# The convolution module of a two-layer encoder: block-product matrices kept, layouts changed through DRAM, contiguous writes

## The chip, the cores and the metric

The kernel runs on the 8 NeuronCores of one Trainium2 chip. Each core takes one of the 8 batch elements and runs the same program; no data passes between cores. The time is device microseconds of the slowest core. Engines are named as in the profile: PE (TensorE matmuls), DVE (VectorE), ACT (ScalarE), POOL (GpSimd), SP (SyncE, here only a DMA queue). SPq, ACTq and POOLq are the queues on which these engines issue DMAs.

## The reference

Two layers over 2064 tokens (16 meta tokens and 2048), 1024 channels. Only the first layer's mixer is touched by the change:

```python
def mixer_ab(x, w_in, b_in, conv_w, conv_b, n_g, n_b, pool_w, pool_scale, w_out, b_out):
    h = x @ w_in + b_in                                   # (B, L, 1536)
    a_val, a_gate, u_b = jnp.split(h, [D_A, 2 * D_A], axis=-1)   # 512 each
    a = a_val * jax.nn.sigmoid(a_gate)
    a = dwconv(a, conv_w, conv_b)                         # depthwise, 31 taps
    a = jax.nn.silu(layer_norm(a, n_g, n_b))
    p = multiscale_pool(u_b.reshape(bsz, length, N_POOL, POOL_C))   # windows 2, 4, 8, 16
    p = jnp.einsum("blgc,gcd->blgd", p, pool_w).reshape(bsz, length, D_B) * pool_scale
    return jnp.concatenate([a, p], axis=-1) @ w_out + b_out
# layer 0: h = LN(alpha*h + mixer_ab(h)); h = LN(alpha*h + conv_glu(h)); layer 1 alike, with a short gated conv
```

## The kernel before, in words

Channels lie on the 128 partitions, tokens along the free axis, in two halves h=0 and h=1 of 1032 tokens, each of three tiles of 344. `hb` is the bf16 copy of the stream that matmuls read, `hr` the f32 residual; `hr` starts as x (`load_hr`) and is scaled by alpha with `b_out` added (`scale_hr`, 48 pieces of 128x344) before the mixer's output is added to it. Weights come in groups of 512 KB through four slots, `ringA`; a group is fetched when the group three places ahead of it is first used, which needs PE to have left its slot. All these weight DMAs stand on POOL's queue in order. `ringB` is used as scratch (`ac32`) in the mixer.

The program is written as one list of operations; each engine executes its own in the order of that list and waits on semaphores for what it reads. LayerNorm work is deferred: `ln_chain(base=, per=)` puts the steps of its tiles behind a number of PE units (`S.pe_unit()`) counted from the place where it is called, and an operation that touches the same buffers forces them out earlier.

The mixer's stages, in program order: `p_in` h=0 (gate and value projections, four groups j of 128 channels, three tiles each, then tanh and identity on ACT and one GLU product on DVE), `p_u` h=0 (two weight groups, then twelve pool units), `p_conv` h=0, LayerNorm of the conv output (`p_lna`), `p_in` h=1, `p_conv` h=1, `p_lna` h=1, then `out` h=0, `u` h=1, `out` h=1, each `out` followed by the main LayerNorm of its half, and then the first feed-forward layer (FFN).

The 31-tap convolution runs on PE as a block product: four time phases q times 32 channels on the partitions, 16 channel groups g, nine 128x128 matrices each (`NB`=9) made of `mask` and the tap table `wtab`. `build_mx` makes the nine matrices of one group in one instruction of 1152 elements, alternately on POOL and DVE, into four buffers `mxs` in turn; so each half makes all 16 groups again. The phase layout is made by DMA: for each j, 16 small SBUF-to-SBUF DMAs of 32 partitions (L773) take `abuf` to `xq`, and after the convolution four more per group g (L825) take the result from a `tf` slot (there are four) back to `ac32`. These 256 DMAs stand on SP's queue. The GLU product (L762) writes `abuf` with the time steps of a phase apart, and the LayerNorm's silu (L886) writes its bf16 output with a step of four elements.

## Time and profile before

| | us |
|---|---|
| median of three runs | 1683.89 |
| the profiled execution, whole | 1684.23 |
| its span on the slowest core (core 1) | 1682.7 |
| PE busy in the span | 1469.3 |
| DVE, ACT, POOL busy | 1040.3, 815.1, 242.2 |

The cores' spans lie between 1674.7 and 1682.7 us. Times in the rows below are microseconds from the span's start, on core 1.

### The profile page before, as it was taken

Reading aid. Unit: us, or ns where it says so; the run is one execution under the profiler, and the core shown is the slowest. Engines: PE = TensorE matmul, PEld = TensorE weight load, DVE = VectorE, ACT = ScalarE, POOL = GpSimd, SP = SyncE. Lnnn points to the kernel's source line nnn. Section 1 sums busy time; section 2 is a strip of 40 time slices with the busy share of each in tenths; the row PEclk is TensorE's granted clock in tenths of the full one; section 3 lists DMA queues with packets and bytes.
Section 4 is the critical chain, followed back from the end, with each engine's and each line's share of the span. In section 5 each row is a group of like instructions: output and inputs, shape, how many; then the busy total and the mean of one; then the engine's idle time right before and its main releaser. Section 6 shows DMA issues by size and latency. Waiting matters only on the chain.

```text
span 1682.7 us, 26233 instructions; the slowest of 8 cores (1674.7 to 1682.7 us)
## 1 busy us (share of the span) xinstructions
PE 1469.3 (87%) x9948; PEld 971.7 (58%) x9948; DVE 1040.3 (62%) x1784; ACT 815.1 (48%) x1387; POOL 242.2 (14%) x377
## 2 busy tenths in 40 slices
PE   2377564777999999999999899889999999999996
PEld 1245343445666666666666566556666666666666
DVE  0426572749778722877624884895778722877747
ACT  0133452564877602877403441442777602776435
POOL 3206442001111100111100000000111100211100
PEclk9779776989999999999999999999999999999998
DMA  9481312304544444444453334334344544566512
GB/s 146 88 225 33 62 44 53 63 13 69 84 71 76 68 70 65 65 74 76 75 79 63 61 58 68 60 55 76 63 73 77 83 69 65 83 123 126 93 41 68
DMA packets 85097, 126.40 MB, mean 75 GB/s; under 512 B 7920, under 2 KB 47728, under 8 KB 84976
## 3 DMA queue, kind: packets, MB, share of 16 engines
q0 software_dynamic: 58688, 100.88, 37.7%
q1 hardware_dynamic: 20048, 15.41, 3.4%
q10 hardware_dynamic: 6240, 8.45, 1.8%
q8 instruction: 82, 1.34, 0.3%
q14 instruction: 39, 0.32, 0.1%
HBM read 210.78 MB, written 8.39 MB: 130 GB/s over the span
## 4 chain that ended last, share of the span: by engine, by line
PE 67%; DVE 16%; ACT 4%; SPq 4%; issue 3%; DMA 2%; ACTq 2%; POOL 1%; DVEq 0%; POOLq 0%
PE ps L512 39%; PE ps L1001 14%; PE ps L519 5%; SPq L825 4%; PE ps L1079 3%; PE ps L559 2%; DMA arena<-ttab 2%; PE ps L561 2%; DVE hr L590 2%; DVE hr L586 2%; DVE ps L575 2%; ACTq L713 2%; DVE zz L540 1%; DVE cb L902 1%; DVE arena L1155 1%
## 5 line engine op out<-in xcount | busy, mean ns | idle before, releaser
L512 PE MATMUL ps<-hb,ringA 128*128 128x344 bf16 (+9 forms) x5952 | 897.6, 313 | 106.8 <-ACT tf L755 34.8
L512 PEld LDWEIGHTS ps<-hb,ringA 128*128 128x128 bf16 x5952 | 586.8, 99 | 412.8 <-issue 116.6
L1001 PE MATMUL ps<-arena,ringB 128*128 128x344 bf16 (+3 forms) x1584 | 232.4, 309 | 0.0
L469 POOL DMA_DIRECT2D ringA<-wA x140 | 100.4, 718 | 848.3 <-PE ps L512 674.3
L663 ACT ACTIVATE hb<-hr,PT 128x344 bf16<-128x344 f32 (+4 forms) x144 | 96.7, 672 | 249.1 <-DVE hr L590 247.8
L938 ACT ACTIVATE gb<-ps,PT 128x344 bf16<-128x344 f32 (+3 forms) x264 | 144.7, 548 | 124.3 <-PE ps L512 124.2
L1001 PEld LDWEIGHTS ps<-arena,ringB 128*128 128x128 bf16 x1584 | 153.3, 97 | 78.6
L538 ACT ACTIVATE zz<-hr 128x344 bf16<-128x344 f32 (+8 forms) x200 | 85.8, 471 | 133.7 <-DVE hr L692 52.2
L1008 DVE TENSOR_TENSOR hr<-ps,hr 128x344 f32<-128x344 f32 (+3 forms) x72 | 37.2, 517 | 176.6 <-PE ps L1001 176.6
L902 DVE SCALAR_TENSOR_TENSOR cb<-gb,PT,cb 128x1031 f32<-128x1031 bf16 (+3 forms) x60 | 77.7, 1295 | 75.8 <-ACT cb L942 75.6
L519 PE MATMUL ps<-arena,ringA 128*128 128x344 bf16 (+2 forms) x768 | 115.8, 312 | 5.2 <-ACT tf L821 4.4
L942 ACT ACTIVATE cb<-ps,DT,PT 128x344 f32<-128x344 f32 (+2 forms) x180 | 115.4, 641 | 7.7 <-DVE arena L966 0.4
L559 PE MATMUL ps<-zz,ones 128*128 128x344 bf16 (+8 forms) x224 | 43.1, 340 | 66.5 <-ACT zz L538 35.7
L519 PEld LDWEIGHTS ps<-arena,ringA 128*128 128x128 bf16 x768 | 75.1, 98 | 44.9 <-issue 6.4
L590 DVE TENSOR_TENSOR hr<-hr,ps 128x344 f32<-128x344 f32 (+8 forms) x200 | 98.7, 493 | 0.1
L586 DVE TENSOR_TENSOR hr<-hr,ps 128x344 f32<-128x344 f32 (+8 forms) x200 | 98.2, 491 | 0.3
L966 DVE SCALAR_TENSOR_TENSOR arena<-ps,PT,cb 128x344 bf16<-128x344 f32 (+2 forms) x180 | 95.5, 570 | 2.5 <-PE ps L512 2.3
L567 DVE TENSOR_TENSOR st<-ps,st 128x344 f32<-128x344 f32 (+8 forms) x31 | 15.7, 505 | 102.8 <-ACT st L566 102.8
L905 DVE SCALAR_TENSOR_TENSOR cb<-gb,PT,cb 128x1031 f32<-128x1031 bf16 (+3 forms) x60 | 77.7, 1295 | 2.1
L575 DVE RECIPROCAL ps<-st 128x344 f32<-128x344 f32 (+8 forms) x31 | 69.3, 2236 | 10.8 <-ACT st L571 10.7
L666 DVE TENSOR_SCALAR hr<-hr,DT 128x344 f32<-128x344 f32 (+4 forms) x144 | 66.2, 460 | 7.6 <-ACT hb L663 7.4
L559 PEld LDWEIGHTS ps<-zz,ones 128*128 128x128 bf16 x224 | 22.1, 105 | 84.3 <-issue 73.0
(94 smaller groups left out, 1397.0 us busy)
## 6 DMA issues: line engine op xcount, KB each, us to landing
ringA<-wA POOLq DMA_DIRECT2D x140, 512.0 KB, 5.7
ringB<-wB POOLq DMA_DIRECT2D x27, 704.0 KB, 6.9
hr<-xT ACTq DMA_DIRECT2D x6, 1376.0 KB, 23.7
ringB<-tf SPq DMA_DIRECT2D x128, 32.2 KB, 1.9
outT<-hr SPq DMA_DIRECT2D x2, 1376.0 KB, 6.5
hb<-wB POOLq DMA_DIRECT2D x10, 256.0 KB, 6.7
arena<-arena SPq DMA_DIRECT2D x128, 16.6 KB, 3.4
hb<-xT POOLq DMA_DIRECT2D x8, 262.0 KB, 12.5
```

Of the source, the lines that this page charges most:

```text
L469: S.op("pool", lambda e, s=s, g=g: e.dma_start(out=ringA[:, s], in_=wA[g], max_dma_last_dim=4096), writes=[("rA", s)], dma=("dA", s))
L512: inst = pe.matmul(bk[:, 0:b - a], wslot[:, kc, c0:c0 + 128], hb[:, kc, a:b], start=(kc == 0), stop=(kc == 7))
L519: inst = pe.matmul(bk[:, 0:n], wslot[:, kc, c0:c0 + 128], src(kc, sa, n), start=(kc == 0), stop=(kc == nk - 1))
L559: inst = pe.matmul(bm[:, 0:n], ones[:, :], zbv[:, zo + c, 0:n], start=(c == 0), stop=(c == nch - 1))
L575: S.op("dve", lambda e: e.reciprocal(out=bm[:, 0:n], in_=st_a), reads=[ka_], writes=[km])
L586: S.op("dve", lambda e: e.tensor_tensor(out=src(c), in0=src(c), in1=v(bm[:, 0:n]), op=ALU.mult), reads=keys[c] + [km] + xr, writes=keys[c])
L590: S.op("dve", lambda e: e.tensor_tensor(out=src(c), in0=src(c), in1=v(be[:, 0:n]), op=ALU.add), reads=keys[c] + [ke] + xr, writes=keys[c])
L663: S.op("act", lambda e: e.activation(out=hb[:, c, a:b], in_=hr[:, c, a:b], func=AF.Identity, bias=pcol(bname, li * 8 + c), scale=pcol(gnam ...
L938: S.op("act", lambda e, i=i, a=a, n=n: e.activation(out=gb[:, a - lo + 1:a - lo + 1 + n], in_=ps[i][:, 0:n], func=AF.Identity, bias=pcol(" ...
L942: S.op("act", lambda e, i=i, oa=oa, no=no: e.activation(out=cb[:, oa - lo:oa - lo + no], in_=ps[i][:, 0:no], func=AF.Identity, bias=dcol(" ...
L966: S.op("dve", lambda e, i=i, a=a, n=n: e.scalar_tensor_tensor(out=hid[:, j, a - lo:a - lo + n], in0=ps[3 + i][:, 0:n], scalar=pcol("ffn_b_ ...
L1001: inst = pe.matmul(bk[:, 0:n], wslot[:, kc, :], hid[:, kc, a - lo:a - lo + n], start=(kc == 0), stop=(kc == NFC - 1))
```

## The change

- The 16 x 9 matrices are made once, on DVE, after the small constants and ahead of everything else there, and kept: for the first 128 in the bytes of the second half of `hr` (`mx_run`), for the last 16 in `cb2`. `mask` is now the first DMA on POOL's queue.
- The second half of `hr` can so be loaded only after the convolution of h=1; `load_hr` moves from ACT's queue to POOL's, the first half behind the weights that `p_in` j=1 asks for, the second half at the end of `p_conv` h=1. `scale_hr` moves from POOL to DVE (first half, two pieces behind each pool unit of `p_u` h=0) and ACT (second half, behind each pool unit of `p_u` h=1). POOL is left with DMA issues and a few small operations.
- `abuf` goes to `xq` through DRAM (`xd`): one write and four reads per j. The convolution's result goes to `ac32` through DRAM (`cd`): one write per g, and one read (`fetch`) three groups later.
- GLU and silu write contiguously and read with steps.
- `ln_chain` bases: 4 instead of 1 for `p_lna`, 13 instead of 10 for the main LayerNorm of h=0.

```diff
+    xd = nc.dram_tensor("xd", [2, 4, 128, PH, XQ], BF16, kind="Internal").ap()
+    cd = nc.dram_tensor("cd", [2, 16, 128, HB_T], F32, kind="Internal").ap()
-    mxs = [cbflat[:, i * MXE:(i + 1) * MXE] for i in range(3)] + [gbflat[:, 0:MXE]]
+    def mx_run(b0, n):
+        if b0 < 128:
+            return hr[:, b0 // 16, HT:T].bitcast(BF16)[:, (b0 % 16) * 128:(b0 % 16 + n) * 128]
+        return cbflat[:, (b0 - 128) * 128:(b0 - 128 + n) * 128]
...
+    def scale_hr(eng):
+        t, c = scale_todo.pop(0)
+        if eng == "act":
+            S.op("act", lambda e: e.activation(out=hr[:, c, a:b], in_=hr[:, c, a:b], func=AF.Identity,
+                                               bias=pcol("b_out_ab", c), scale=ALPHA), ...)
+        else:
+            S.op("dve", lambda e, c=c, a=a, b=b: e.tensor_scalar(out=hr[:, c, a:b], in0=hr[:, c, a:b], scalar1=ALPHA, ...
     def load_hr(t0, n):
-            S.op("act", lambda e, a=a, b=b: e.dma_start(out=hr[:, :, a:b], in_=xT[:, :, a:b]),
+            S.op("pool", lambda e, a=a, b=b: e.dma_start(out=hr[:, :, a:b], in_=xT[:, :, a:b]),
+                 writes=[k for c in range(NCH) for k in hr_keys(c, a, b)] + (MXK if t == 3 else []), dma=("s_x", t))
-    def build_mx():
-        S.op("dve" if i % 2 else "pool", lambda e: e.tensor_tensor(
+    def build_mx(g):
+        b = 0
+        while b < NB:
+            n = min(NB - b, 16 - (g * NB + b) % 16)
+            S.op("dve", lambda e, b=b, n=n: e.tensor_tensor(
+                out=mx_run(g * NB + b, n).rearrange("p (k m) -> p k m", m=32),
...
-                        out=abuf[:, j, :, t0:t1].rearrange("p q t -> p t q"),
-                        in0=th[:, 0:n].rearrange("p (t q) -> p t q", q=PH), scalar=1.0,
-                        in1=vh[:, 0:n].rearrange("p (t q) -> p t q", q=PH), op0=ALU.add, op1=ALU.mult),
+                        out=abuf[:, j, :, t0:t1],
+                        in0=th[:, 0:n].rearrange("p (t q) -> p q t", q=PH), scalar=1.0,
+                        in1=vh[:, 0:n].rearrange("p (t q) -> p q t", q=PH), op0=ALU.add, op1=ALU.mult),
-                    scale_hr(3 if h == 1 else 0)
-                if h == 0 and j % 2:
-                    load_hr(3 * (j // 2), 3)
+                if h == 0 and j == 1:
+                    load_hr(0, 3)
+                S.op("sp", lambda e, j=j: e.dma_start(out=xd[h, j], in_=abuf[:, j, :, :]), ...
                 for q in range(PH):
-                    for k in range(4):
-                        S.op("sp", lambda e, j=j, q=q, k=k: e.dma_start(out=xq[q * 32:q * 32 + 32, j * 4 + k, :], ...
+                    S.op("sp", lambda e, j=j, q=q: e.dma_start(
+                        out=xq[q * 32:q * 32 + 32, j * 4:j * 4 + 4, :],
+                        in_=xd[h, j].rearrange("(k c) q t -> c k q t", k=4)[:, :, q, :]), ...
@@ p_u, behind each pool unit
+                    for _ in range(2):
+                        scale_hr("dve" if h == 0 else "act")
+        def fetch(g):
+            j, k = g // 4, g % 4
+            S.op("sp", lambda e: e.dma_start(out=ac32[k * 32:k * 32 + 32, j, :, :],
+                                             in_=cd[h, g].rearrange("(q c) t -> c q t", q=PH)), ...
@@ p_conv, for each g
-                build_mx()
-                for q in range(PH):
-                    S.op("sp", lambda e, j=j, q=q, k=k, sg=sg: e.dma_start(out=ac32[k * 32:k * 32 + 32, j, q, :], ...
+                S.op("sp", lambda e, g=g, sg=sg: e.dma_start(out=cd[h, g], in_=sg[:, 0:HB_T]), ...
-                scale_hr(h)
+                if g >= 3:
+                    fetch(g - 3)
+            for g in (13, 14, 15):
+                fetch(g)
+            if h == 1:
+                load_hr(3, 3)
@@ p_lna
-                    S.op("act", lambda e: e.activation(out=cat(h, c, a - lo, TT).rearrange("p (t q) -> p q t", q=PH), in_=src(c),
+                    S.op("act", lambda e: e.activation(out=cat(h, c, a - lo, TT).rearrange("p (t q) -> p t q", q=PH),
+                                                       in_=src(c).rearrange("p q t -> p t q"),
-            ln_chain(items, base=1, per=7, split0=False)
+            ln_chain(items, base=4, per=7, split0=False)
@@ p_out
-            scale_hr(100)
-                     **(dict(base=10, per=7, merge=2) if h == 0 else dict(stride=4)))
+                     **(dict(base=13, per=7, merge=2) if h == 0 else dict(stride=4)))
@@ start of the program
+    S.op("pool", lambda e: e.dma_start(out=mask[:, :], in_=ttab_d[:, NTAB:NTAB + 32]), writes=["wtab"], dma="s_mk")
     S.op("pool", lambda e: e.dma_start(out=ident[:, :], in_=ctab_d[:, 0:128]), writes=["ident"], dma="s_id")
...
-    S.op("pool", lambda e: e.dma_start(out=mask[:, :], in_=ttab_d[:, NTAB:NTAB + 32]), writes=["wtab"], dma="s_mk")
-    for _ in range(4):
-        build_mx()
...
+    for g in range(16):
+        build_mx(g)
     stage_m0(0, ["in", "u", "conv", "lna"])
```

Three places in the order of instructions. First POOL's queue at the program's start, with waits (`s_s_wt` is the landing of `wtab`, `s_pe` a count of PE's work, `s_dA_n` the landing in ringA slot n). Before:

```order
L1180 DMA ident<-ctab 128x128
L1183 DMA hb<-xT 128x2x524 x8
L469 DMA ringA<-wA 128x2x1024
L1187 DMA hb<-xT 128x1016 x4
L469 DMA ringA<-wA 128x2x1024
L1187 DMA hb<-xT 128x1016 x4
L1191 DMA poolw_sb<-poolw 128x512
L469 DMA ringA<-wA 128x2x1024 x2
L1193 DMA arena<-ttab 128x32 [waits s_s_wt]
```

Now:

```order
L1195 DMA arena<-ttab 128x32 [waits s_s_wt]
L1196 DMA ident<-ctab 128x128
L1199 DMA hb<-xT 128x2x524 x8
L474 DMA ringA<-wA 128x2x1024
L1203 DMA hb<-xT 128x1016 x4
L474 DMA ringA<-wA 128x2x1024
L1203 DMA hb<-xT 128x1016 x4
L1207 DMA poolw_sb<-poolw 128x512
L474 DMA ringA<-wA 128x2x1024 x2
L748 MEMSET arena 128x16x4
L474 DMA ringA<-wA 128x2x1024 [waits s_dA_0,s_pe]
L722 DMA hr<-xT 128x8x344 x3
```

The load of `mask`, which waits for `wtab`, went from behind the stream of x and weights to ahead of it, and three `hr` loads came in between the fifth and the sixth weight group.

Second, SP's queue in the convolution of h=1, now (before, that stretch is one row, L825 DMA ringB<-tf 32x258 x64):

```order
L836 DMA cd<-tf 128x258 [waits s_act] x4
L816 DMA ringB<-cd 32x4x258 [waits s_dCw_0,s_dve,s_act]
L836 DMA cd<-tf 128x258 [waits s_act]
L816 DMA ringB<-cd 32x4x258 [waits s_dCw_1]
L836 DMA cd<-tf 128x258 [waits s_act]
L816 DMA ringB<-cd 32x4x258 [waits s_dCw_2]
```

A write of one group and a read of the group three before it alternate, and each read waits for its write to have landed (`s_dCw`).

Third, PE from `p_in` h=1 (the last x16 rows of L512 or L517) over the convolution to `out` h=0; the zz<-ones matmuls are the statistics of a LayerNorm tile. Before:

```order
L815 MATMUL ps<-arena,cb 128x258 x9
L559 MATMUL ps<-zz,ones 128x344 x4
L561 MATMUL ps<-zz,ones 128x344 x4
...
L519 MATMUL ps<-arena,ringA 128x344 x16
L559 MATMUL ps<-zz,ones 128x344 x4
L561 MATMUL ps<-zz,ones 128x344 x4
L519 MATMUL ps<-arena,ringA 128x344 x112
L559 MATMUL ps<-zz,ones 128x344 x4
L561 MATMUL ps<-zz,ones 128x344 x4
L519 MATMUL ps<-arena,ringA 128x344 x64
```

Now:

```order
L828 MATMUL ps<-arena,hr 128x258 x36
L564 MATMUL ps<-zz,ones 128x344 x4
L566 MATMUL ps<-zz,ones 128x344 x4
...
L524 MATMUL ps<-arena,ringA 128x344 x64
L564 MATMUL ps<-zz,ones 128x344 x4
L566 MATMUL ps<-zz,ones 128x344 x4
L524 MATMUL ps<-arena,ringA 128x344 x112
L564 MATMUL ps<-zz,ones 128x344 x4
L566 MATMUL ps<-zz,ones 128x344 x4
L524 MATMUL ps<-arena,ringA 128x344 x16
```

The statistics of the first two tiles of h=1 moved back by three units of 16 matmuls in `out` h=0, so that one unit, not four, is left behind the second.

## Rows read from the trace of the kernel before

**Rows 1.** Windows by stage: length, busy us (count) of PE, PEld, DVE, ACT, POOL; PEclk.

```profile
186.00:234.00 48.00, 34.06 (x206) 21.00 (x205) 41.02 (x42) 29.77 (x49) 25.61 (x33) 0.86 0.28 51
...
323.00:381.00 58.00, 42.54 (x234) 24.81 (x233) 27.10 (x68) 38.97 (x78) 1.43 (x2) 0.84 0.11 19
381.00:420.00 39.00, 30.69 (x210) 20.10 (x208) 37.19 (x85) 15.66 (x29) 4.59 (x8) 0.96 0.43 71
420.00:1682.00 1262.00, 1216.03 (x8400) 811.67 (x8398) 832.24 (x1459) 653.89 (x1097) 131.74 (x257) 0.99 0.44 74
```

**Rows 2.** Timeline of PE: start us, us, what [idle before it <-releaser].

```profile
28.41 8.68 PE L512 MATMUL ps<-hb,ringA 128*128 128x352 bf16 x48 [28.41 <-DMA ringA<-wA]
...
121.60 0.31 PE L843 MATMUL ps<-arena,ident 128*128 128x344 bf16 x1
...
139.72 3.14 PE L815 MATMUL ps<-arena,cb 128*128 128x258 bf16 x27
...
184.19 1.31 PE L559 MATMUL ps<-zz,ones 128*128 128x344 bf16 x4 [18.31 <-ACT zz L538]
...
286.25 1.31 PE L559 MATMUL ps<-zz,ones 128*128 128x344 bf16 x4 [13.40 <-ACT zz L538]
...
346.88 0.31 PE L843 MATMUL ps<-arena,ident 128*128 128x344 bf16 x1
...
400.17 14.16 PE L519 MATMUL ps<-arena,ringA 128*128 128x344 bf16 x96
...
419.70 2.45 PE L512 MATMUL ps<-hb,ringA 128*128 128x344 bf16 x8 [5.37 <-DVE hr L692]
```

**Rows 3.** Waits of PE, 0 to 420 us: total us, times, longest us.

```profile
PE ps L512 <- ACT tf L755: 34.8, 3, 25.0
```

**Rows 4.** Timeline of DVE.

```profile
51.47 1.36 DVE L724 TENSOR_TENSOR cb<-arena 128x1152 bf16<-128x1152 bf16 x1 [51.47 <-DMA arena<-ttab]
...
380.27 2.30 DVE L575 RECIPROCAL ps<-st 128x344 f32<-128x344 f32 x1
```

**Rows 5.** Timeline of ACT and of its DMA queue.

```profile
71.13 14.88 ACTq L713 DMA_DIRECT2D hr<-xT  x3
...
241.30 3.70 ACT L886 ACTIVATE arena<-ringB,PT 128x344 bf16<-128x344 f32 x4 [3.15 <-DVE ringB L590]
```

**Rows 6.** SP's DMA queue: two stretches of its timeline.

```profile
141.47 40.77 SPq L825 DMA_DIRECT2D ringB<-tf  x64
...
242.59 41.70 SPq L825 DMA_DIRECT2D ringB<-tf  x64
```

**Rows 7.** DMA issues: KB of one, median us from issue to landing.

```profile
ringB<-tf SPq DMA_DIRECT2D x128, 32.2 KB, 1.9
...
outT<-hr SPq DMA_DIRECT2D x4, 147.0 KB, 2.0
...
arena<-ttab SPq DMA_DIRECT2D x1, 288.0 KB, 6.1
...
PT<-pt SPq DMA_DIRECT2D x1, 228.0 KB, 2.8
```

**Rows 8.** Windows of 5 us; the last figures are DMA share and GB/s.

```profile
35.00:40.00 5.00, 2.09 (x15) 1.17 (x12) 0.00 (x0) 0.00 (x0) 0.00 (x0) 1.00 1.05 153
...
85.00:90.00 5.00, 3.14 (x11) 1.60 (x12) 2.80 (x2) 2.88 (x6) 0.00 (x0) 0.50 1.04 245
```

**Rows 9.** The store of the output: issue times in ns, min/median/max.

```profile
L673 SPq DMA_DIRECT2D outT<-hr x10: 372/534/647, 1484.2 to 1680.4; - x10
```

**Rows 10.** Groups by line, 0 to 420 us.

```profile
L762 DVE SCALAR_TENSOR_TENSOR arena<-tf 128x348 bf16<-128x348 f32 (+1 forms) x24 | 42.5, 1843 | 20.0 <-ACT tf L758 20.0
...
L886 ACT ACTIVATE arena<-ringB,PT 128x344 bf16<-128x344 f32 x24 | 25.4, 1142 | 29.6 <-DVE ringB L590 29.5
...
L692 DVE TENSOR_TENSOR hr<-ps,hr 128x344 f32<-128x344 f32 x48 | 22.7, 512 | 2.0 <-PE ps L519 2.0
...
L571 ACT ACTIVATE st<-st,DT 128x344 f32<-128x344 f32 x9 | 5.2, 583 | 1.3 <-DVE st L567 1.2
```

More of the change, by code:

```diff
@@ L698, in build @@
     scale_todo = [(t, c) for t in range(NT) for c in range(NCH)]
-    def scale_hr(n):
-        for _ in range(n):
-            if not scale_todo:
-                return
-            t, c = scale_todo.pop(0)
-            a, b = t * TT, (t + 1) * TT
-            S.op("pool", lambda e, c=c, a=a, b=b: e.tensor_scalar(out=hr[:, c, a:b], in0=hr[:, c, a:b], scalar1=ALPHA,
+    def scale_hr(eng):
+        if not scale_todo:
+            return
+        t, c = scale_todo.pop(0)
+        a, b = t * TT, (t + 1) * TT
+        if eng == "act":
+            S.op("act", lambda e: e.activation(out=hr[:, c, a:b], in_=hr[:, c, a:b], func=AF.Identity,
+                                               bias=pcol("b_out_ab", c), scale=ALPHA),
+                 reads=hr_keys(c, a, b) + ["PT"], writes=hr_keys(c, a, b))
+        else:
+            S.op("dve", lambda e, c=c, a=a, b=b: e.tensor_scalar(out=hr[:, c, a:b], in0=hr[:, c, a:b], scalar1=ALPHA,
                                                                   scalar2=pcol("b_out_ab", c), op0=ALU.mult, op1=ALU.add),
@@ L921, in stage_ffn @@
             pad = 0 if h == 0 else nh + 1
-            S.op("pool", lambda e, x=x, pad=pad: e.memset(gb2[:, x, pad:pad + 1], 0.0), writes=[("g2", x, y) for y in range(5)] + MXK)
+            S.op("pool", lambda e, x=x, pad=pad: e.memset(gb2[:, x, pad:pad + 1], 0.0), writes=[("g2", x, y) for y in range(5)])
         cbs = [(cb2[:, 0, :], [("cb", 0)]), (cb2[:, 1, :], [("cb", 1)]),
@@ L944, in g_part @@
                     bias=dcol("w1b", l * 22 + j), scale=cw(1, j)),
-                    reads=[("ps", i), "PT", "DT"], writes=kcb + (MXK if l == 0 and h == 0 and j < 2 else []))
+                    reads=[("ps", i), "PT", "DT"], writes=kcb + (MXK[14:] if l == 0 and h == 0 and j < 2 else []))
                 S.pe_unit()
```

45 lines of the change are left out of this document (18 added, 27 removed).

## The prediction

> **What bounds the kernel now.** I read the windows by stage first, because busy shares over the whole span mix two regimes. From 420 us to the end PE is busy 1216 of 1262 us at a granted clock of 0.99 (the 2.4 GHz level) [rows 1]; the change edits nothing there, so I carry that part over as it is. All that can move lies before the first FFN matmul at 419.70 us [rows 2]. The working below is a walk through six checkpoints on PE's timeline: first conv matmul of h=0, first LayerNorm statistics of h=0, end of that LayerNorm, first statistics of h=1, first pool unit of h=1, first FFN matmul.
>
> In that stretch three things hold PE up. The first is the start: PE's first matmul is at 28.41, and then it waits for the tanh's output on ACT three times, 34.8 us in all, once 25.0 [rows 3]. ACT itself waits for a bias that DVE computes, and DVE does nothing before 51.47: its first instruction is a matrix build that waits for the `mask` DMA [rows 4], which stands behind the whole stream on POOL's queue. Later ACT issues `hr` loads for 14.88 us from 71.13 [rows 5], and again for the other half, and computes no tanh meanwhile. The second is the drain of each convolution: 64 DMAs leave SP in 40.77 and 41.70 us, 0.64 us each [rows 6], and PE stands idle 18.31 and 13.40 us before the first statistics, which wait for the result in its old layout [rows 2]. The third is DVE: 41.02 of 48 us busy in LayerNorm h=0, 37.19 of 39 in the main LayerNorm before FFN, while ACT has 39 of 58 in the stage between [rows 1].
>
> The profiled execution took 1684.23 us (0.34 above the median of 1683.89), and the sum is made against it, with checkpoints before and after.
>
> **Start to the convolution of h=0 (before: 139.7).** Moving `mask` ahead frees DVE's constants, which now also stand ahead of the builds; the tanh bias is there when the first matmul ends, and the 25 us wait goes. DVE takes all 16 builds: 16 x 1.36 [rows 4] = 22 us; cover is the wait for the first x and weights (first GLU at about 34 us); without it, some 10 us would fall on the first GLU. POOL's eight builds per half go, and so do DVE's in `p_in` and conv h=1. What gets late: POOL's first instruction now waits for `wtab` to land, a 288 KB load with a median of 6.1 us, while 228 KB beside it took 2.8 [rows 7]. That bounds the delay of everything queued behind it on POOL (ident, x, weights) at 0 to 6 us; I take 3, because other work had to be issued first anyway. PE then starts at about 31.
>
> The next late thing is data. The stream's x and weights arrived until about 51 us and will until 54.5. Behind it now come on one queue weight group 4 (0.52 MB at the 153 GB/s that the stream had in 35:40, 3.4 us), the `hr` half (4.2 MB; the earlier `hr` load ran at 245 GB/s in 85:90 [rows 8], so 17.3 us) and weight group 5 (3.4 us): it lands at 54.5 + 3.4 + 17.3 + 3.4 = 78.6. PE, free of the tanh wait, reaches that group (the second of `u`) at about 70 and waits some 8 us; its work there ends at 87. The bounds are 0 us (the DMA engines share the load fairly and the group comes earlier) and 25 (the `hr` load at half that rate). Pool units took 139.72 - 121.60 = 18.1 us [rows 2]; 24 scale pieces on DVE between them at the 0.51 us of the add on the same shape [rows 10] are 12 us beside them, of which I put 1 on the path. Convolution at 106: **-34**.
>
> **Convolution h=0 to its statistics (before: 44.5).** 64 DMAs become 16 writes and 16 reads. Their issue cost on SP is not in the trace for such shapes. The nearest rows: 0.64 us each for 32 partitions [rows 6], and the store of the output, 1024 rows per DMA, issued in 0.37 to 0.65 us [rows 9]. I take 0.64: 32 x 0.64 = 20.5 us; the bounds are 0.37 (12 us) and four times 0.64, as the write covers four times the partitions (16 x 2.56 + 16 x 0.64 = 51 us). Behind the last write come its landing in DRAM, 2.0 us as the stores, and the read's landing, 1.9 to 2.8 [rows 7]: 25 in all, statistics at 131: **-19.5**. The added wait, each read for a write three groups earlier, holds only what is queued behind it on SP, the next write; three groups at 1.3 us cover a landing of 2.0.
>
> **LayerNorm h=0 (before: 184.2 to 245.0 [rows 2, 5]).** DVE bounds it (41 of 48). GLU with strided writes takes 1.84 us; the f32 add with contiguous operands and as many elements takes 0.51 [rows 10]. The bounds for the new GLU, which reads with steps, are 0.51 and 1.84; I take 0.51, because in the rows only strided writing is slow and a PSUM-side read with steps is not there to see. 12 GLUs in the stage: 12 x 1.33 = 16 us less. The LayerNorm steps come three PE units later (base 4), which at 2.36 us per unit (14.16/6 [rows 2]) is what DVE already has in hand, so 2 of the 16 are given back: 47 us, end at 178: **-14**.
>
> One rule speaks against that. The trace shows 1.84 us when the output's steps are wide and never a case where the inputs' are. The Trainium skill, "SBUF — State Buffer", section "Door 1: The DMA port swizzle", says that SBUF works in 16-byte lines, that full rate needs at least two hits per line, and that "each access that crosses to a new line pays a penalty"; it makes no difference between reading and writing. The new GLU reads f32 with a step of 16 bytes, one hit per line, so by that rule it would pay as before; no row here decides it. What it would give is rival A.
>
> **To the statistics of h=1 (before: 41.2).** `p_in` h=1's last GLU is out of the way, 28 DMAs x 0.64 = 17.9, plus landings 2.0 and 2.8: 23, at 201: **-18**. The second `hr` half loads behind it; its first reader is a scale in `u` h=1, far behind.
>
> **To the pool units of h=1 (before: 60.7).** The statistics of two LayerNorm tiles come two units earlier on the path, 4.7 us; silu writes contiguously, 8 of them on the path from 1.14 to the 0.58 of the contiguous f32 activation [rows 10], 4.5 us; the main LayerNorm's base of 13 sets three units behind tile 1, +3. 54 us, at 255: **-7**.
>
> **To FFN (before: 72.8).** 24 scale pieces now stand on ACT, 24 x 0.58 = 14 us, hidden by ACT's 19 idle us of 58 [rows 1]. But tile 1's statistics of the main LayerNorm now stand one unit, not four, ahead of the end of `out` h=0, and from its reciprocal at 380.27 [rows 4] to FFN it took 39 us in which DVE had no room (37 of 39). That tail moves back by about 10, less the pool's 2 (no scale on POOL): 81, FFN at 336: **+8**.
>
> The sum is -34 - 19.5 - 14 - 18 - 7 + 8 = -84, and 1684 - 84 = **1600**. The sizes left open above (mask -3, the wait for group 5 -8, the tail -10, scales -1, issue at 0.37 us in both drains -8.5 and -7.5) add up to -38; all of them at once is unlikely, so the forecast's own range is 1568 to 1615, the upper end by mask +3 and half of the first drain's upper bound, +12.
>
> **Rivals.** A: strided reading costs what strided writing did. Then the 12 GLUs in the DVE-bound stage give back nothing: 16 us, **1616**. For it: the step that was on the output is now on the input, with as many elements. Against: in the rows the two slow lines, GLU and silu, are those that write with steps, and the silu is slow although its output's step is only four elements [rows 10].
>
> B: the round trip through DRAM drains no faster than the small DMAs did, which is the change not doing what it says: writes cost 2.5 us of issue, or the reads land late. 19.5 + 18 = 37 comes back: **1637**. For it: a read waits for a write, two landings in a row. Against: the output's stores with more rows per DMA [rows 9].
>
> C: the `hr` load, now ahead of weights on one queue, runs at half of 245 GB/s since it meets the stream's tail: +17 at the start, and +10 where the second half is ahead of the weights of `out`: **1627**. For it: the share is already above 1 in both windows [rows 8].
>
> D, slower than before: SP executes in order, so a read that waits for its write keeps the next write, with it the `tf` slot, ACT's evacuation and PE. The loop takes a third of (landing + issue) per group. At 2.0 us of landing it is hidden; at 7.7 us of landing the loop is as slow as before (2.6 us per group); to lose all the rest and 2% it must cost 84 + 34 = 118 us over 32 groups, 3.7 each, that is about 15 us of landing: **1718**. The rows have 1.9 to 2.8.
>
> **Chances and range.** Forecast 0.60; A 0.14; B 0.10; C 0.07; A, B and C together (16 + 37 + 27 = 80, 1680, no change) 0.05; D 0.04. The likeliest is 1600. The range runs from the forecast's lower end, 1568, over A, C and B, to 1640. A measurement here tells 2% from no change (1650 is that line): faster 0.91, same 0.05, slower 0.04.
>
> **What would show it.** PE's first matmul near 31 us and no wait for tanh above a few us; a wait for a ringA DMA near 70 to 78 (absent: the weights came beside `hr`); SP's pairs at about 1.3 us per group in the convolution; GLU near 0.5 us and silu near 0.6 (1.8 and 1.1 would be A); statistics about 25 and 23 us after the convolutions begin; FFN at 336. The likeliest errors are a cost of DVE work that now stands in the first 40 us, and a late `hr` or weight load.

## The result

The changed kernel takes 1666.81 us in the median, 1661.63 in the profiled execution, against 1683.89 before: a ratio of 0.9893, 95% interval 0.9867 to 0.992. It is faster by 1.1%, 17 to 23 us, clear of its interval though inside the 2% that the prediction calls no change; the forecast was 84. The time lies outside the stated range (1568 to 1640). In some executions of any of these kernels the cores of one die run at a lower clock and take longer; comparisons leave them out.

The timeline of PE after the change, which answers to [rows 2] (start us, us, what, and in brackets the idle time before and what ended it):

```profile
31.56 8.75 PE L517 MATMUL ps<-hb,ringA 128*128 128x352 bf16 x48 [31.56 <-DMA ringA<-wA]
...
89.17 8.98 PE L517 MATMUL ps<-hb,ringA 128*128 128x349 bf16 x48 [12.06 <-DMA ringA<-wA]
...
116.05 14.09 PE L828 MATMUL ps<-arena,hr 128*128 128x258 bf16 x126
...
155.58 4.85 PE L517 MATMUL ps<-hb,ringA 128*128 128x352 bf16 x16 [12.23 <-ACT tf L761]
160.23 1.09 PE L564 MATMUL ps<-zz,ones 128*128 128x344 bf16 x4
...
253.77 3.81 PE L524 MATMUL ps<-arena,ringA 128*128 128x344 bf16 x16 [18.31 <-DVE hr L697]
257.42 0.75 PE L564 MATMUL ps<-zz,ones 128*128 128x344 bf16 x4
...
313.13 0.31 PE L858 MATMUL ps<-arena,ident 128*128 128x344 bf16 x1
...
376.56 7.16 PE L524 MATMUL ps<-arena,ringA 128*128 128x344 bf16 x48
386.41 2.45 PE L517 MATMUL ps<-hb,ringA 128*128 128x344 bf16 x8 [2.69 <-DVE hr L697]
397.12 2.45 PE L564 MATMUL ps<-zz,ones 128*128 128x344 bf16 x8 [8.27 <-ACT zz L543]
...
400.77 49.45 PE L517 MATMUL ps<-hb,ringA 128*128 128x344 bf16 x338
```

FFN's first eight matmuls start 33 us earlier than before, but the work that runs without a break starts only at 400.77, behind LayerNorm statistics that wait. Before, that run began here:

```profile
425.54 24.66 PE L512 MATMUL ps<-hb,ringA 128*128 128x344 bf16 x168
```

So the stretch ahead of FFN became 24.8 us shorter, and the span with it (1682.7 to 1659.7); my last checkpoint was set a few matmuls too early. Against the forecast, stage by stage on the profiled core (the last column is the best version of the experiments, e11):

| us | before | forecast | after | e11 |
|---|---|---|---|---|
| start to convolution h=0 | 139.7 | 106 | 116.1 | 102.0 |
| to its statistics | 44.5 | 25 | 44.2 | 25.4 |
| to the end of LayerNorm h=0 | 60.8 | 47 | 44.0 | 47.9 |
| to the statistics of h=1 | 41.2 | 23 | 53.2 | 20.5 |
| to the pool units of h=1 | 60.6 | 54 | 55.7 | 61.6 |
| to FFN's first matmul | 72.8 | 81 | 73.3 | 75.5 |
| (to FFN's unbroken run) | 78.7 | | 87.6 | 81.8 |

The two drains of the convolutions gave nothing or lost. The waits of PE ahead of 420 us (total, times, longest), which answer to [rows 3], and the queues behind them, POOL's and SP's:

```profile
PE ps L517 <- DMA ringA<-wA: 48.2, 3, 31.6
PE ps L524 <- DVE hr L697: 19.3, 2, 18.3
...
PE ps L524 <- ACT tf L833: 13.8, 5, 11.9
```

```profile
41.55 2.69 POOL L722 DMA_DIRECT2D hr<-xT  x3
48.96 0.70 POOL L474 DMA_DIRECT2D ringA<-wA  x1 [4.72 <-PE ps L517]
...
213.47 2.64 POOL L722 DMA_DIRECT2D hr<-xT  x3 [38.38 <-PE ps L828]
```

```profile
117.79 3.30 SPq L836 DMA_DIRECT2D cd<-tf  x4
...
142.35 5.90 SPq L816 DMA_DIRECT2D ringB<-cd  x4
...
236.58 13.44 SPq L816 DMA_DIRECT2D ringB<-cd  x4
```

The tanh wait of 25 us is gone. In its place PE waits 12.06 us for a weight group that was issued at 48.96, behind 4.2 MB of `hr`, and landed at about 89. In the second drain, PE waits for DVE, DVE for the data: its last four reads take 13.44 us to go out, beside the second `hr` load. DMA issues (KB each, median us from issue to landing):

```profile
hr<-xT POOLq DMA_DIRECT2D x6, 1376.0 KB, 28.7
cd<-tf SPq DMA_DIRECT2D x32, 129.0 KB, 6.0
ringB<-cd SPq DMA_DIRECT2D x32, 129.0 KB, 5.9
```

For the last two the forecast had 2.0 and 1.9 to 2.8 [rows 7]. Of DVE's work, the builds (timeline) and the groups that answer to [rows 10]:

```profile
14.94 19.53 DVE L729 TENSOR_TENSOR hr<-arena 128x1152 bf16<-128x1152 bf16 x22
```

```profile
L768 DVE SCALAR_TENSOR_TENSOR arena<-tf 128x348 bf16<-128x348 f32 (+1 forms) x24 | 19.0, 792 | 32.1 <-ACT tf L764 32.0
...
L901 ACT ACTIVATE arena<-ringB,PT 128x344 bf16<-128x344 f32 x24 | 22.9, 993 | 16.5 <-DVE ringB L595 16.5
```

Builds cost 22 us and end at 36.9, just as the first GLU's turn comes. GLU fell from 1843 to 792 ns, silu from 1142 to 993 only.

### The profile page after: what moved, and what is told of

Read it like the earlier page. It is cut to its first block, busy times and chain, and to the rows that moved or that the text cites. A ratio compares the mean times of both kernels' runs of the same rounds, so it can differ in the third digit from the quotient of the medians.

```text
span 1659.7 us, 25963 instructions; the slowest of 8 cores (1656.2 to 1659.7 us)
## 1 busy us (share of the span) xinstructions
PE 1460.4 (88%) x9948; PEld 968.5 (58%) x9948; DVE 1001.0 (60%) x1816; ACT 824.2 (50%) x1411; POOL 167.4 (10%) x319
## 3 DMA queue, kind: packets, MB, share of 16 engines
q8 instruction: 82, 1.34, 0.3%
## 4 chain that ended last, share of the span: by engine, by line
PE 69%; DVE 14%; DMA 8%; ACT 5%; issue 2%; POOL 0%; SPq 0%; ACTq 0%; DVEq 0%; POOLq 0%
PE ps L517 41%; PE ps L1016 14%; PE ps L524 5%; DMA cd<-tf 4%; DMA ringA<-wA 3%; PE ps L1094 3%; PE ps L564 2%; PE ps L566 2%; DVE hr L595 2%; DVE hr L591 2%; DVE ps L580 2%; DVE zz L545 1%; DVE arena L1170 1%; DVE cb L917 1%; PE ps L858 1%
## 5 line engine op out<-in xcount | busy, mean ns | idle before, releaser
L517 PE MATMUL ps<-hb,ringA 128*128 128x344 bf16 (+9 forms) x5952 | 895.5, 313 | 95.0 <-DMA ringA<-wA 48.2
L517 PEld LDWEIGHTS ps<-hb,ringA 128*128 128x128 bf16 x5952 | 585.7, 99 | 399.2 <-issue 105.6
L1016 PEld LDWEIGHTS ps<-arena,ringB 128*128 128x128 bf16 x1584 | 153.3, 97 | 78.6
L543 ACT ACTIVATE zz<-hr 128x344 bf16<-128x344 f32 (+8 forms) x200 | 85.4, 469 | 133.8 <-DVE hr L697 52.2
L524 PE MATMUL ps<-arena,ringA 128*128 128x344 bf16 (+2 forms) x768 | 119.0, 316 | 33.9 <-DVE hr L697 19.3
L524 PEld LDWEIGHTS ps<-arena,ringA 128*128 128x128 bf16 x768 | 75.5, 99 | 76.5 <-issue 37.3
L697 DVE TENSOR_TENSOR hr<-ps,hr 128x344 f32<-128x344 f32 (+2 forms) x96 | 47.5, 513 | 37.2 <-PE ps L524 37.2
```

Of the source, the lines that this page charges most:

```text
L517: inst = pe.matmul(bk[:, 0:b - a], wslot[:, kc, c0:c0 + 128], hb[:, kc, a:b], start=(kc == 0), stop=(kc == 7))
L524: inst = pe.matmul(bk[:, 0:n], wslot[:, kc, c0:c0 + 128], src(kc, sa, n), start=(kc == 0), stop=(kc == nk - 1))
L1016: inst = pe.matmul(bk[:, 0:n], wslot[:, kc, :], hid[:, kc, a - lo:a - lo + n], start=(kc == 0), stop=(kc == NFC - 1))
```

## The experiments

The first theory: the loss is (1) the first `hr` half in front of weights, (2) the DRAM round trip, whose small rows keep the DMA engines full, (3) the second `hr` half, which meets the second drain. All runs are read by the same checkpoints, each the median over the eight cores' timelines, since one core's start moves by some us between executions (us from the span's start; "run" is FFN's unbroken run). Times are medians, or single executions (*), the ratio is to the kernel before on the same chip. The times of e1, e2 and e4 scatter by 21 to 23 us, and the profiled execution of e12 took 1681.42, so the argument goes by the checkpoints. They scatter too: the first convolution begins between 110.4 and 118.0 us in the nine kernels that are alike up to it, after and e1, e3 to e6, e10, e13 and e16.

| | conv h0 | stats h0 | conv h1 | its end | stats h1 | pool h1 | run | us | ratio |
|---|---|---|---|---|---|---|---|---|---|
| before | 133.3 | 179.1 | 212.7 | 255.1 | 278.0 | 338.8 | 417.8 | 1683.89 | |
| after | 112.3 | 154.6 | 175.8 | 207.1 | 253.2 | 309.1 | 396.8 | 1666.81 | 0.9893 |
| e1 | 115.9 | 157.1 | 182.9 | 214.2 | 238.8 | 295.4 | 384.4 | 1653.09 to 1675.37 | 0.9876 (0.9822 to 0.993) |
| e2 | 102.8 | 145.6 | 166.9 | 197.8 | 244.2 | 300.7 | 388.8 | 1654.76 to 1678.17 | 0.9909 (0.9872 to 0.9947) |
| e3 | 113.7 | 165.9 | 188.4 | 227.1 | 266.3 | 323.2 | 411.3 | 1677.56 | 0.9954 (0.9926 to 0.9982) |
| e4 | 114.0 | 158.6 | 180.4 | 211.3 | 255.1 | 311.1 | 399.2 | 1681.58 | 0.9975 (0.9938 to 1.0012) |
| e5 | 112.5 | 152.3 | 174.2 | 204.9 | 250.0 | 306.0 | 393.8 | 1665.4 | 0.9888 (0.9836 to 0.9941) |
| e6 | 113.9 | 144.7 | 166.8 | 197.1 | 233.6 | 289.7 | 377.5 | 1642.91* | |
| e7 | 102.6 | 144.4 | 165.9 | 196.7 | 223.0 | 279.2 | 367.0 | 1631.4 and 1655.23 | 0.9758 (0.9588 to 0.9928) |
| e8 | 102.7 | 146.2 | 167.7 | 198.4 | 222.7 | 278.9 | 366.9 | 1634.35 | 0.9713 (0.964 to 0.9785) |
| e9 | 102.2 | 134.7 | 156.0 | 186.3 | 204.5 | 260.6 | 348.5 | 1619.82 and 1622.44 | |
| e10 | 110.4 | 146.8 | 168.2 | 198.9 | 242.8 | 298.6 | 386.4 | 1650.79* | |
| e11 | 102.5 | 128.9 | 159.6 | 185.2 | 195.7 | 256.2 | 338.5 | 1604.16 | 0.9526 (0.9504 to 0.9547) |
| e12 | 119.2 | 164.1 | 196.4 | 239.2 | 263.1 | 323.7 | 402.2 | 1666.79 | 0.9908 (0.9882 to 0.9934) |
| e13 | 113.6 | 145.2 | 166.6 | 197.2 | 236.5 | 292.4 | 380.3 | 1645.39* | |
| e14 | 112.2 | 153.5 | 176.2 | 208.4 | 252.9 | 309.5 | 397.5 | 1668.03* | |
| e15 | 102.8 | 147.7 | 178.3 | 212.3 | 236.0 | 296.6 | 378.9 | 1644.35* | |
| e16 | 118.0 | 157.9 | 189.6 | 219.4 | 264.0 | 320.2 | 408.1 | 1676.98* | |

**e1, the second `hr` half later.**

```diff
-            if h == 1:
-                load_hr(3, 3)                  # end of p_conv
+            if ln_idx == 0 and h == 0 and gi == 2:
+                load_hr(3, 3)                  # out_proj, third weight group
```

> The changed kernel with one edit: the second half of hr is loaded two weight groups of the output projection later, when the result of the second convolution is back. Theory (the load of 4.2 MB shares the DMA engines with the drain of the second convolution and stretches it): the first statistics of h=1 come about 40 to 45 us after the end of LayerNorm h=0 instead of 53, cd landings fall from up to 18.6 to about 6 us, and the whole is 8 to 14 us faster than the changed kernel's 1661.6, about 1650. Rival (the drain of h=1 is held by the order on DVE and ACT, not by the load): within 3 us of the changed kernel.

From the end of the second convolution to its statistics: 24.6 us instead of 46.1. Its last four reads (SP's timeline, core 0):

```profile
224.34 5.48 SPq L818 DMA_DIRECT2D ringB<-cd  x4
```

The load cost the drain 21.5 us, as the theory has it; 12.4 of it show at FFN, since this run was 7 us later into the second convolution. Before this drain took 22.9, so by this checkpoint the round trip without the load is no faster; but the base of 4 has its part in that (e11).

**e2, the first `hr` half later.**

```diff
-                if h == 0 and j == 1:
+                if h == 0 and j == 2:
                     load_hr(0, 3)
```

> The changed kernel with one edit: the first half of hr is loaded behind the second weight group of u instead of ahead of it. Theory (the group waited 40 us behind the load on POOL's queue): PE's wait of 12.1 us before that group goes, the convolution of h=0 begins at about 104 instead of 116 us, the whole is about 10 us faster, near 1651. Rival (the DMA engines are shared and full, so the group comes no sooner, or the scaling on DVE now waits for hr and holds the pool units' edges): the convolution begins within 3 us of 116, and the time is the changed kernel's.

The wait of 12 us for the second group of `u` is gone; PE runs through `p_in`'s last two groups and `u` in one piece (its timeline), and the convolution starts 9.5 us earlier.

```profile
53.77 31.12 PE L517 MATMUL ps<-hb,ringA 128*128 128x352 bf16 x192 [5.21 <-DMA ringA<-wA]
```

**e3, the result without the round trip.**

```diff
-                S.op("sp", ... dma_start(out=cd[h, g], in_=sg[:, 0:HB_T]), ...)
+                for q in range(PH):
+                    S.op("sp", ... dma_start(out=ac32[k * 32:k * 32 + 32, j, q, :],
+                                             in_=sg[q * 32:q * 32 + 32, 0:HB_T]), ...)
-                if g >= 3:
-                    fetch(g - 3)               # and the last three behind the loop
```

> The changed kernel with the convolution's result taken to ac32 as before, by four DMAs of 32 partitions per group from on-chip memory to on-chip memory, and no round trip through DRAM there. Theory (the round trip moves twice the bytes, keeps the 16 DMA engines full, and so costs as much as the 64 small DMAs): the data of h=0 are back about 43 us after the convolution begins instead of 38, those of h=1 sooner than with the round trip, since half the bytes meet the hr load; the whole within 10 us of the changed kernel on either side. Rival (the round trip does save the issue time of 64 DMAs, and something behind it eats the gain): 15 us or more slower than the changed kernel.

The first drain takes 52.2 us instead of 42.3, FFN's run comes 14.5 later. The rival was nearer: the detour does save 10 us in the first drain. What the theory had wrong shows in e4.

**e4, reads of 4128 bytes.**

```diff
-    cd = nc.dram_tensor("cd", [2, 16, 128, HB_T], ...)
+    cd = nc.dram_tensor("cd", [2, 16, 32, PH, HB_T], ...)
-    out=cd[h, g]                                          # write
+    out=cd[h, g].rearrange("c q t -> q c t")
-    in_=cd[h, g].rearrange("(q c) t -> c q t", q=PH)      # read
+    in_=cd[h, g]
```

> The changed kernel with cd laid out in DRAM so that each read takes 32 rows of 4128 bytes instead of 128 pieces of 1032 bytes; the writes stay as they are. Theory (the DMA engines are full with small packets): the reads cost a fraction, the drain of h=0 gets 6 to 10 us shorter and that of h=1 about as much, the whole 10 to 18 us faster than the changed kernel, about 1648. Rival (what holds the drain is the landing of each write through four staging slots, latency and not throughput): the reads don't matter, 0 to 3 us.

The drain takes 44.6 us. Windows of the first drain, after the change and in e4; the last two figures are DMA share and GB/s:

```profile
120.00:145.00 25.00, 20.15 (x158) 14.74 (x156) 0.68 (x2) 6.88 (x15) 0.71 (x1) 1.00 0.81 141
```

```profile
120.00:145.00 25.00, 22.76 (x153) 16.01 (x150) 0.68 (x2) 6.48 (x14) 0.71 (x1) 0.81 0.53 139
```

The DMA engines' share fell from 0.81 to 0.53 and the rate stayed at 140 GB/s. Full DMA engines do not bound the drain; that part of the theory fell.

**e5, eight staging slots**, and **e6, rows 1536 bytes apart**, were two answers to that.

```diff
+                if g % 2:                      # e5: every other group through gb2
+                    sg = gb2.rearrange("p a w -> p (a w)").bitcast(F32)[:, i * HB_T:(i + 1) * HB_T]
```

```diff
-    cd = nc.dram_tensor("cd", [2, 16, 128, HB_T], ...)    # e6
+    cd = nc.dram_tensor("cd", [2, 16, 128, 384], ...)     # [..., 0:HB_T] is written and read
```

> The changed kernel with eight staging slots for the convolution's result instead of four (the four more lie in gb2, which is idle here). The run with longer read rows took down the theory that full DMA engines bound the drain: their share fell by a third and the landing stayed at 6 us. New theory (latency: with four slots and about 6 us from a write's issue to its landing, 16 groups take 24 us whatever the engines could move): with eight the groups leave at PE's and SP's pace, the last write goes 6 to 8 us earlier in each half, from the convolution of h=0 to its statistics 35 us instead of 42 to 44, the whole 6 to 12 us faster than the changed kernel. Rival (the writes share a fixed rate, so more of them in flight only land later, at 9 to 12 us): no change within 3 us.

> The changed kernel with the rows of cd 1536 bytes apart instead of 1032. Theory (a row that begins in the middle of a line of DRAM makes a write land late: xd's writes, with rows of 2112 bytes, land in about 2.5 us when nothing else runs, cd's in 4 to 7): cd's landing falls to 3 to 4 us and the drain of h=0 gets 6 to 10 us shorter. Rival (the eight cores' traffic or the number of rows sets the landing, not where they begin): 5 to 6 us as before.

Slots gave nothing clear of the scatter: the first drain took 39.8 us, in runs that do not change it (after, e1, e2, e7, e14, e16) 39.9 to 42.8. This decides between neither theory. The writes did not land later, as the rival has it: the landing stayed near 5.7 us. Nor did they leave earlier, so latency was not overlapped: the last write went out 24.1 us after the convolution's first matmul, in the changed kernel 24.6 (medians). What held them shows in the waits of ACT and of SP's queue in the first drain, in the changed kernel (core 5) and in e5 (core 4):

```profile
ACT tf L833 <- DMA cd<-tf: 11.9, 9, 3.5
SPq L306 <- DMA cd<-tf: 12.9, 9, 2.9
```

```profile
ACT gb L838 <- DMA cd<-gb: 2.2, 1, 2.2
SPq L306 <- DMA cd<-tf: 9.7, 4, 6.3
SPq L306 <- DMA cd<-gb: 6.9, 5, 3.0
```

ACT hardly waits for a slot any more, but SP waits no less than before: each read stands three groups behind its write, and while it waits for that write to land the next write stands behind it. That is the loop of the prediction's rival D. The edit took away one of two limits of about the same size; a run with reads further behind was not made.

The distance gave 11.5 (30.8), FFN's run 19.3, though nothing else changed. The landing in e6 (core 3):

```profile
cd<-tf SPq DMA_DIRECT2D x16, 129.0 KB, 2.8
ringB<-cd SPq DMA_DIRECT2D x16, 129.0 KB, 3.2
```

**e10 and e13, rows 1088 and 1544 bytes apart** (272 and 386 in place of 384) ask which property of the rows it is.

> The changed kernel with the rows of cd 1088 bytes apart, 17 x 64. If it is enough that each row begins on a multiple of 64 bytes: cd lands in 3 to 3.6 us, as with 1536, and the convolution of h=0 is 31 us from its statistics. If it takes a wider boundary, or the distance itself spreads the rows better: between 3.6 and 5.6 us.

> The changed kernel with the rows of cd 1544 bytes apart: as far as in the run with 1536, but all but every eighth row begin off a multiple of 64 bytes. If the start of a row sets the landing: 5 to 6 us, as in the changed kernel, and about 42 us from the convolution of h=0 to its statistics. If the distance does: about 3.2 us and 31 us.

Median landing in the first drain, again the median of the cores: 1032 bytes 5.7 us for a write and 5.6 for a read, 1088 bytes 4.1 and 4.2, 1536 bytes 3.1 and 3.3, 1544 bytes 3.3 and 3.5. The start of a row on a multiple of 64 is neither needed (1544) nor enough for the whole effect (1088); the wider distance is what goes with the shorter landing.

**e7 and e8, both `hr` loads later**, e8 with e5's slots too; the diffs are those of e1, e2 and e5.

> The changed kernel with both halves of hr loaded later, the edits of the two runs before together. Theory: their gains add, since they lie in different stages: convolution of h=0 at 103 instead of 112 us (median of the cores), 24 instead of 46 us from the end of the second convolution to its statistics, FFN's first LayerNorm statistics at about 366 instead of 395, the whole 25 to 30 us faster than the changed kernel, about 1635. Rival (what one gives back the other takes, through the weights behind the later load): 15 us or less.

> Both later loads and eight staging slots. If latency through the slots bounds the drains: 6 to 12 us faster than with the later loads alone, about 1625. If the writes share a rate: the same as with the later loads alone.

FFN's run comes 29.8 us earlier, against 12.4 and 8.0 apart (e1's had begun late): the gains add. The slots add nothing (366.9); reads stand three groups behind here too.

**e9, both later and rows 1536 apart; e11, the old bases as well.**

```diff
-            ln_chain(items, base=4, per=7, split0=False)  # e11
+            ln_chain(items, base=1, per=7, split0=False)
-                     **(dict(base=13, per=7, merge=2) if h == 0 else dict(stride=4)))
+                     **(dict(base=10, per=7, merge=2) if h == 0 else dict(stride=4)))
```

> The three edits that paid so far, on the changed kernel: both halves of hr loaded later, rows of cd 1536 bytes apart. Theory (the forecast's two missing sums were the drain, by where DRAM rows begin, and the hr loads in the way): they add up, since one lies in the start, one in h=1's drain and one in both: convolution of h=0 at 103 us, 30 us to its statistics, 15 to 18 us from the end of the second convolution to its statistics, the whole 1610 to 1620. Rival (the drain of h=1 overlaps what the later load already gave): 1630, no better than the later loads alone.

> The three edits, and the LayerNorm bases of the kernel before (1 and 10 for 4 and 13). By the forecast's terms the base of 4 costs nothing while DVE is behind anyway, and that of 13 moves the main LayerNorm's second tile some 8 to 10 us toward the end of the stage: going back should give 5 to 10 us. Rival (with the data back earlier PE would stand at the statistics that come too soon, as it did before): 0, or a loss of up to 10 us.

e9: FFN's run 48.3 us earlier than after, the time 1620 to 1622. e11: 10.0 more, 1604.16, the fastest here. The end of the stage in e9 and in e11 (PE's timelines, slowest cores):

```profile
353.02 2.45 PE L564 MATMUL ps<-zz,ones 128*128 128x344 bf16 x8 [8.26 <-ACT zz L543]
...
356.75 60.83 PE L517 MATMUL ps<-hb,ringA 128*128 128x344 bf16 x416
```

```profile
335.79 2.36 PE L564 MATMUL ps<-zz,ones 128*128 128x344 bf16 x8 [0.46 <-ACT zz L543]
...
339.15 60.83 PE L517 MATMUL ps<-hb,ringA 128*128 128x344 bf16 x416
```

The base of 4 also moves the checkpoints. In the changed kernel 64 matmuls of `p_in` h=1 stand between the convolution of h=0 and its statistics, in e11 (and before) 16 (e11's PE timeline, core 2):

```profile
117.92 2.55 PE L517 MATMUL ps<-hb,ringA 128*128 128x352 bf16 x16
127.44 1.30 PE L564 MATMUL ps<-zz,ones 128*128 128x344 bf16 x4 [6.97 <-ACT zz L543]
```

With the base of 1 the statistics of h=0 come 26.4 us after the convolution begins, with that of 4 32.5 (e9), and the stage behind them, to the second convolution, takes 30.7 instead of 21.3. In h=1 they come 10.5 instead of 18.2 us after the convolution's end.

**e12, one line of the change on the kernel before.**

```diff
+    S.op("pool", ... dma_start(out=mask[:, :], ...), dma="s_mk")   # now ahead of ident
     S.op("pool", ... dma_start(out=ident[:, :], ...), dma="s_id")
```

> The kernel before with one edit: the mask load is the first on POOL's queue. Theory (the wait of 25 us for the tanh's bias hung on that load alone): PE's wait goes, the convolution of h=0 begins 15 to 20 us earlier than before, and with nothing else of the change the kernel is 14 to 20 us faster, near 1667, which is all that the whole change gave. Rival (without the wait PE is held by the hr loads on ACT's queue, 14.9 us each, or by weights): 5 us or less.

1666.79 us: as fast as the whole change. The 25 us wait for the tanh became 7.4 (waits of PE), where the `hr` loads on ACT's queue are in the way (ACT's timeline):

```profile
PE ps L512 <- ACT tf L755: 7.4, 1, 7.4
```

```profile
48.54 18.51 ACTq L713 DMA_DIRECT2D hr<-xT  x3
77.24 11.58 ACTq L713 DMA_DIRECT2D hr<-xT  x3
```

**e14, GLU and silu write with steps again.**

```diff
-                        out=abuf[:, j, :, t0:t1],                     # in0, in1: "p (t q) -> p q t"
+                        out=abuf[:, j, :, t0:t1].rearrange("p q t -> p t q"),   # in0, in1: "p (t q) -> p t q"
-    out=cat(...).rearrange("p (t q) -> p t q", q=PH), in_=src(c).rearrange("p q t -> p t q")
+    out=cat(...).rearrange("p (t q) -> p q t", q=PH), in_=src(c)
```

> The changed kernel with GLU and silu written as before: they read contiguously and write with steps. By the forecast's term the GLU goes from 0.79 back to 1.84 us, silu from 0.99 to 1.14, and the part of LayerNorm h=0 that lies between its first statistics and the second convolution gets 10 to 13 us longer again (21 to 33 us), as much as the whole. Rival (DVE had room there once the builds had left it): under 5 us.

```profile
L768 DVE SCALAR_TENSOR_TENSOR arena<-tf 128x348 bf16<-128x348 f32 (+1 forms) x24 | 40.0, 1709 | 14.3 <-ACT tf L764 14.2
```

GLU took 1.71 us again, and the stage 22.7 us instead of 21.2, FFN's run 0.7 later: nothing. The forecast's reason for the gain in LayerNorm h=0 fell.

**e15, the best version without the round trip** (e11 with e3's edit).

> The version with both later hr loads, 1536-byte rows and the bases of before, but the convolution's result goes directly, by 64 small DMAs in each half, with no round trip. If the round trip pays once its rows are right: the drain of h=0 takes 43 to 45 us instead of 26, that of h=1 20 to 25 instead of 10 from the end of the convolution, the whole 25 to 35 us slower, near 1635. If direct is as good without the hr load beside it: within 8 us of 1604.

The first drain takes 44.9 us instead of 26.4, the second 23.7 instead of 10.5; 1644.35 against 1604.16. With its rows spread the round trip is worth 40 us.

**e16, POOL busy beside LayerNorm h=0.** Twelve products are added whose result nothing reads.

```diff
+                    if h == 1:                 # behind each unit of p_in
+                        S.op("pool", ... tensor_tensor(out=gb2 (1152 elements), in0=mask ..., in1=wtab ..., op=ALU.mult), ...)
```

> The changed kernel with twelve extra products of 1152 elements on POOL, one behind each unit of p_in of h=1, of the kind that POOL made before (2.86 us each); nothing reads them. Theory (POOL's work slows DVE's beside it, and its leaving is what shortened LayerNorm h=0): DVE's casts in that stage go from 0.34 to 0.8 us or more, GLU above 0.9, and from the first statistics of h=0 to the second convolution it takes 26 to 33 us instead of 21. Rival (PE bounds the stage at 26 us of matmuls whatever DVE does, and the later LayerNorm base made it so): single instructions get longer, the stage stays within 2 us.

From the statistics to the second convolution it takes 31.7 us instead of 21.2, and from convolution to convolution, two checkpoints that the base does not move, 71.6 instead of 63.5. DVE's groups in that stage (count | busy us, mean ns), before, after and in e16:

```profile
L762 DVE SCALAR_TENSOR_TENSOR arena<-tf 128x348 bf16<-128x348 f32 (+1 forms) x9 | 17.9, 1988 | 1.4 <-ACT tf L758 1.4
L540 DVE CAST zz<-ringB 128x344 bf16<-128x344 f32 x4 | 5.5, 1404 | 0.0
```

```profile
L768 DVE SCALAR_TENSOR_TENSOR arena<-tf 128x348 bf16<-128x348 f32 (+1 forms) x8 | 6.4, 795 | 5.5 <-ACT tf L764 5.5
...
L545 DVE CAST zz<-ringB 128x344 bf16<-128x344 f32 x4 | 1.2, 335 | 0.0
```

```profile
L768 DVE SCALAR_TENSOR_TENSOR arena<-tf 128x348 bf16<-128x348 f32 (+1 forms) x11 | 14.7, 1342 | 3.4 <-ACT tf L764 3.4
L545 DVE CAST zz<-ringB 128x344 bf16<-128x344 f32 x5 | 4.9, 1020 | 7.5 <-DMA ringB<-cd 7.5
L580 DVE RECIPROCAL ps<-st 128x344 f32<-128x344 f32 x1 | 2.3, 2311 | 1.4 <-ACT st L576 1.4
```

With POOL computing beside it the cast takes three times as long; the reciprocal is the same with and without. With the base of 4, POOL's leaving is what shortened this stage, and not the contiguous writes. The 33.6 us of before are not the same measure, since the base of 1 leaves 48 more matmuls in the stage: with that base and POOL idle, e11 and e15 still take 30.7 and 30.6.

## Why the forecast was wrong, step by step

**Start to the convolution (-34; measured -21.0 in the medians, in e2 -30.5).** Mask, constants and builds were right: PE starts at 31.56, no wait for ACT in `p_in` h=0 above 0.7 us, builds hidden. What failed is the time taken for weight group 5. It was to land at 78.6, behind an `hr` load of 17.3 us; the three DMAs of that load landed 27.3 to 42.6 us after their issue, and the group at 89.0. PE's wait, put at 8 us between bounds of 0 and 25, was 12.1, on top of 4.6 for an earlier group. That is rival C's first half, and e2 shows it.

**Convolution to its statistics (-19.5; measured -3.5 in the medians).** This is the step that failed most. It took the landing of writes and reads from DMAs of other shapes, 2.0 and 1.9 to 2.8; they land in 5.7 and 5.6. The issue, which the step put in front at 0.64 us, is 0.3 (median 328 ns for a write, 320 for a read) and does not bound this drain. Nor do three groups cover the landing, as the step has it: ACT waits for slots and SP for writes that a read needs, each some 11 us (median of the cores), and two landings stand in a row at the end. That is rival B, by the second of the two mechanisms that it named (late landing, not issue), with D's loop at a small size. Spreading the rows alone gives -15.0 (e6). The rest of the miss is a term that the step put at nothing: the base of 4 sets 48 matmuls ahead of these statistics, 6.1 us by e9 and e11. e11, with spread rows and the base of 1, reaches -19.4.

**LayerNorm h=0 (-14; measured -16.8 on the profiled core).** Near in size, wrong in reason, and so luck. The GLU term of 12 x 1.33 us is worth nothing (e14). The base, for which the sum gave 2 us back, took the same 48 matmuls out of this stage, and POOL's idleness had no term. To the second convolution (medians) the stage takes with the base of 1 33.6 us with POOL at work (before) and 30.7 without (e11), with that of 4 31.7 (e16) and 21.2 (after): by these kernels, of which before and e11 differ in more than that, the gain needs both. Rival A, strided reads as dear as strided writes, is out: 0.79 against 1.71 us. The Trainium skill's note on 16-byte lines ("SBUF — State Buffer", "Door 1: The DMA port swizzle"), weighed in the prediction, agrees with the trace only in part: reading with a step of 16 bytes costs 0.79 us where the contiguous add costs 0.51, but half of what writing with a step costs.

**To the statistics of h=1 (-18; measured +12.0 on that core).** Three causes: landings as above; the base again (7.7 us by e9 and e11); and the second `hr` half, about which the step said only that it "loads behind" the drain. It was issued when the convolution's matmuls ended, while most of the result was still in staging, and took 21.5 us (e1). That is the load of rival C's second half, but it met the drain and not, as C has it, the weights of `out`.

**To the pool units (-7; measured -5) and to FFN (+8; +8.9 to the unbroken run).** Near in size, with two wrong terms. Silu's 4.5 us did not come: it takes 0.99 us and not 0.58, and with e14's old silu the stage to the pool units takes 56.6 us instead of 55.9 (medians). And the tail ahead of FFN was read off the wrong statistics: those that now stand one unit, not four, ahead of the end of `out` h=0 are `p_lna`'s, four matmuls each. What the base of 13 moves is the last tile of the main LayerNorm, with three units of `out` h=1 behind it (x48 at 376.56) instead of six (x96 at 400.17 [rows 2]). e11 undoes both bases; no run changes one alone. By its checkpoints against e9's that of 13 accounts for 5.6 us of the way to FFN (82.3 instead of 87.9 from the pool units to the run), while that of 4, costed at 2, had taken 4.7 from the convolution of h=0 to the pool units (153.7 instead of 158.4).

B and C as priced, 37 + 27 on 1600, make 1664, close to what was measured, but that is a coincidence of sums: C's 17 us at the start were 13, B's 19.5 in the first drain were 16.0 with the base's 6 among them, and of B's 18 and C's 10 for the second half the `hr` load in the drain alone took 21.5. Together they stood only in a case with A at 1680, and at 0.05. What failed twice is the choice between far ends: the forecast took the row of a quieter or differently shaped transfer. With rows spread, both loads later and the old bases, the kernel runs at 1604.

Open: why rows 1032 bytes apart land late. The four distances do not tell DRAM's own layout from the way in which eight cores' traffic meets there, nor from the place of the buffers, since a wider distance also makes `cd` larger. What reads further behind their writes would give at 1032 bytes. Not isolated: what keeping the matrices is worth in the second convolution (42.4 to 31.3 us), where POOL's and DVE's builds left together.

## What to carry to other kernels

A round trip through DRAM is priced by the landing of its own shape, twice, under the traffic that will run beside it; the nearest rows of other shapes were off by a factor of two to three. When a result only has to change its layout there, try a wider row distance first: it cost one number and gave 19 us. And before a large change is credited with a gain, its smallest part alone should be run: here one moved line alone gave as much as the whole, and the rest became worth 60 us more once a row distance, two load places and two LayerNorm bases were changed. A checkpoint that the change itself moves, as the base moved the statistics, shifts time between stages; one that stays has to stand beside it.

## What was unexpected of the hardware

- Rows of 1032 bytes, written to DRAM and read back, land in 5.7 and 5.6 us when they lie 1032 bytes apart and in 3.1 and 3.3 when they lie 1536 apart, with the same bytes and the same number of packets.
- DMA share is not a bound by itself: at 0.81 and at 0.53 the same drain moved 141 and 139 GB/s.
- DVE's cast of 344 elements takes 0.33 us alone and 1.0 to 1.4 while POOL computes; the GLU 0.79 and 1.34; the reciprocal 2.31 either way. The Trainium skill, "SBUF — State Buffer", "SBUF: two separate sides", has the mechanism: DVE in a mode that uses two ports, or with two inputs from SBUF against a GpSimd operation that reads SBUF, and GpSimd lock one shared port pair for a whole instruction. The trace agrees in the GLU, with two inputs from SBUF, which is hit (e16's products read SBUF), and the reciprocal, with one and its output in PSUM, which is not; in which mode the cast runs no row says. The page was not weighed in the prediction, where it would have pointed to the missing term.
